# A hybrid decoder step: residue-ordered far queries and keys, four near value products, alternating sample buffers, new order at both ends

**Profiler page.** How to read it: one execution, slowest core, us unless ns; L and a number is a source line. 1 busy time by engine, 2 the same in 40 slices (tenths; PEclk the granted TensorE clock), 3 DMA queues, 4 the chain that set the end, 5 groups by cost and what they waited for, 6 DMA issues and landing times.

```text
span 631.0 us, 12218 instructions
## 1 busy us (share of the span) xinstructions
PE 605.3 (96%) x5009; PEld 560.9 (89%) x5009; DVE 314.7 (50%) x654; ACT 277.0 (44%) x560; POOL 95.2 (15%) x182
## 2 busy tenths in 40 slices
PE   7899999999999999999889999889999999999996
PEld 6899999988999999999778877669999999998774
DVE  3953113887325957555335545456737336246134
ACT  6854344577455233336244545455432432322131
POOL 2000100000013315656302422300000000010000
PEclk8999999999999999999969999999999999999999
DMA  8435533221148746776504524321343433252003
GB/s 291 149 102 203 176 123 102 68 68 32 37 132 271 229 155 217 232 226 189 167 33 132 191 70 131 123 73 63 109 132 104 131 119 114 70 169 68 1 2 134
DMA packets 58442, 81.04 MB, mean 128 GB/s; under 512 B 4601, under 2 KB 48177, under 8 KB 58130
## 3 DMA queue, kind: packets, MB, share of 16 engines
q1 hardware_dynamic: 49538, 54.54, 26.7%
q0 software_dynamic: 8848, 25.71, 13.1%
HBM read 72.99 MB, written 7.24 MB: 127 GB/s over the span
## 4 chain that ended last, share of the span: by engine, by line
PE 82%; DMA 6%; DVE 4%; ACT 3%; issue 2%; POOL 1%; POOLq 0%; SPq 0%; DVEq 0%; ACTq 0%
PE pj L769 19%; PE pj L770 18%; PE pj L771 18%; DMA ring<-in_cache_win_kv 2%; PE pt_bank L877 2%; PE ps L769 2%; PE po_bank L917 2%; PE ps L770 2%; PE ps L771 2%; PE ps L780 2%; DMA out<-stage 2%; PE ps L860 2%; PE po_bank L899 1%; PE ps L831 1%; PE ps L1137 1%
## 5 line engine op out<-in xcount | busy, mean ns | idle before, releaser
L769 PE MATMUL pj<-xh,w_hi 128*128 128x260 f32 x1024 | 295.0, 288 | 0.0
L770 PE MATMUL pj<-xh,w_lo 128*128 128x260 f32 x1024 | 290.0, 283 | 0.0
L771 PE MATMUL pj<-xl,w_hi 128*128 128x260 f32 x1024 | 289.8, 283 | 0.0
L769 PEld LDWEIGHTS pj<-xh,w_hi 128*128 128x128 f32 x1024 | 193.7, 189 | 5.1 <-issue 3.8
L770 PEld LDWEIGHTS pj<-xh,w_lo 128*128 128x128 f32 x1024 | 193.7, 189 | 0.2
L771 PEld LDWEIGHTS pj<-xl,w_hi 128*128 128x128 f32 x1024 | 193.7, 189 | 0.0
L1507 DVE TENSOR_TENSOR w_lo<-w_raw,w_hi 128x1024 fp32r<-128x1024 f32 x76 | 90.5, 1221 | 138.6 <-ACT w_hi L1172 138.5
L1172 ACT ACTIVATE w_hi<-w_raw 128x1024 fp32r<-128x1024 f32 x76 | 76.9, 1049 | 0.3 <-DMA w_raw<-in_w_proj_m 0.3
L1233 ACT ACTIVATE gate<-pj 128x260 f32<-128x260 f32 x44 | 17.0, 387 | 72.3 <-PE pj L771 72.3
L1233 ACT ACTIVATE region<-pj 128x260 f32<-128x260 f32 x44 | 17.0, 386 | 70.3 <-PE pj L771 70.1
L1290 ACT ACTIVATE work<-pt_bank 128x512 f32<-128x512 f32 (+3 forms) x40 | 21.3, 533 | 22.1 <-PE pt_bank L877 21.0
(11 more groups left out here) (340 smaller groups left out, 975.9 us busy)
## 6 DMA issues: line engine op xcount, KB each, us to landing
w_raw<-in_w_in SPq DMA_DIRECT2D x64, 512.0 KB, 4.2
ring<-in_cache_diff_kv POOLq DMA_DIRECT2D x32, 256.0 KB, 3.5
out<-stage SPq DMA_DIRECT2D x19, 256.0 KB
ring<-in_cache_mem_kv POOLq DMA_DIRECT2D x16, 256.0 KB, 3.8
w_raw<-in_w_out SPq DMA_DIRECT2D x8, 512.0 KB, 4.5
w_raw<-in_w_mem_kv SPq DMA_DIRECT2D x4, 512.0 KB, 8.1
region<-in_x_prompt SPq DMA_DIRECT2D x4, 512.0 KB, 10.0
q_all<-q_rows POOLq DMA_DIRECT2D x8, 256.0 KB, 3.7
```

Of the source, the lines that this page charges most:

```text
L769: pe.matmul(out, wh, mh, start=(i == 0), stop=False)
L770: pe.matmul(out, wl, mh, start=False, stop=False)
L771: last = pe.matmul(out, wh, ml, start=False, stop=(i == n - 1))
```

**Starting point.**

- median of 3 runs: 635.54 us (635.43 to 635.62)
- profiled execution: 632.77 us
- its span, first to last instruction: 631.0 us
- PE busy: 605.3 us (96%)
- PE weight loads busy: 560.9 us (89%)
- VectorE / ScalarE / GpSimd busy: 314.7 / 277.0 / 95.2 us
- mean granted TensorE clock: 0.988
- GpSimd's DMA queue (software): 25.71 MB
- SyncE's DMA queue (hardware): 54.54 MB

**Task.**

```python
h = rms_norm(x, g_norm) @ w_in            # 8192 columns, split among the branches
# A: differential attention, 4 heads;  M: cross attention into 256 memory rows, 4 heads
def dilated_group(q, k, v, q_idx, window, dil, slopes):          # B, three of these
    idx = q_idx[:, None] - dil * jnp.arange(window // dil + 1)[None, :]
    ...
    s = einsum(q, kg) * 64 ** -0.5 - slopes * (dil * j);  s = where(idx >= 0, s, NEG_INF)
    o = softmax(s) @ vg;  lse = m + log(den)
# groups (window, dilation): (128, 1), (512, 4), (2048, 16), merged by softmax of lse
p_x = (o_x * silu(z_x)) @ w_proj_x        # x in A, B, M
mixed = sum(sigmoid(gate_x) * p_x);  y = rms_norm(x + mixed @ w_out, g_final)
```

**Modification.**

- `evacuate_unit` writes queries and keys of groups 1 and 2 by residue: the first 512 columns of a row of `qbT` or `kbT` hold residues 0, 1, 2, 3, each of 128 tokens. ScalarE reads its bank with a step of 4 and writes four runs of 65 or 63. The eight sample columns are a second operation. `scores_pair` and the jobs of those groups read 128 neighbouring columns.
- `transposes` puts block 0 of a B unit at columns 128 to 255 and block 1 at 0 to 127, so that `values_pair` can serve two query ranges of one key block in one product (two runs of 32 columns). Four products replace six for group 0.
- Sample values have two sets of buffers: even samples `g_fin` (unused until the end) and a new tensor `narrow`, odd samples `ring`. `load_values(b)` waits for sample b-2 (b = 1: for the last scores; b = 0: for nothing) and has a semaphore for each set. Loading sample 0 is moved behind the last jobs' copies and the zeroing of `own_b`.
- At the start `low_scaled(3)` stands before `normalise_x(4)` on VectorE.
- At the end VectorE multiplies columns 0 to 511 by the gain beforehand, while PE works on the second half; ScalarE then scales them by the inverse root, VectorE does columns 512 to 1023 alone; and `final_norm(i-6)` comes before the residual addition of tile i, not after it.

```diff
+        narrow = sb("narrow", [128, 2, 512], f32, early)
...
+        wide_rows = [g_fin[:, :].rearrange("p (t c) -> p t c", t=2), ring[:, 0, :, :]]
+        slim_rows = [narrow, ring[:, 1, :, :]]
...
-                    srcs = [kbT[:, g, h, t:T:4] for h in range(2)] + [v[:, t:T:4] for v in vt]
+                    srcs = [kbT[:, g, h, 128 * t:128 * t + 128] for h in range(2)] + [v[:, t:T:4] for v in vt]
...
             def load_values(b):
-                if b == 0:
+                if b == 1:
                     pool.wait_ge(s_km, NK)
-                else:
-                    pool.wait_ge(s_spv, b)
+                elif b > 1:
+                    pool.wait_ge(s_spv, b - 1)
+                wide, slim, there = wide_rows[b % 2], slim_rows[b % 2], s_vr[b % 2]
...
-                        elif i == NK - 1:
-                            load_values(0)
...
             pool.memset(own_b, 0.0).then_inc(s_ownb, 1)
-            for b in range(1, NS):
+            for b in range(NS):
                 load_values(b)
...
-                        pe.matmul(S[:, 128 + 128 * g:256 + 128 * g], qbT[rows, g, hp, p:T:4], kbT[rows, g, hp, p:T:4],
+                        pe.matmul(S[:, 128 + 128 * g:256 + 128 * g], qbT[rows, g, hp, 128 * p:128 * p + 128],
+                                  kbT[rows, g, hp, 128 * p:128 * p + 128],
                                   start=True, stop=True)
...
-                order = [(1, p, 256, 0, 128), (2, p, 384, 0, 128), (0, 0, 0, 0, 64)]
-                for w in range(1, 4):
-                    order.append((0, w, 128, 32 * w, 32 * w + 32))
-                    if w > 1:
-                        order.append((0, w - 1, 0, 32 * w, 32 * w + 32))
+                order = [(1, p, 0, 128), (2, p, 0, 128)] + [(0, w, 32 * w, min(32 * w + 64, 128)) for w in range(4)]
...
+                        elif row < 3:
+                            rhs = P[:, q0:q0 + 320].rearrange("p (a c) -> p a c", a=2)[:, :, 0:32]
...
+                g, r = divmod(j - 8, 3)
+                if kind == "in" and g in (1, 2) and r < 2:
+                    j0, j1 = a // 4, min(b, T) // 4
+                    row = (qbT, kbT)[r][:, g, tile, :]
+                    last = act.activation(row[:, 0:T].rearrange("p (x y) -> p x y", x=4)[:, :, j0:j1],
+                                          pj_of(u)[:, 0:4 * (j1 - j0)].rearrange("p (y x) -> p x y", x=4), func)
+                    if b > T:
+                        last = act.activation(row[:, T:b], pj_of(u)[:, T - a:b - a], func)
+                    last.then_inc(s_ev, 1)
...
+                    act.wait_ge(s_yr, i - 4)
+                    act.wait_ge(s_yg, t + 1)
+                    act.activation(y_nat[0:r, t, 0:512], y_nat[0:r, t, 0:512], ACT.Copy,
+                                   scale=rstd[0:r, 8 + t:9 + t]).then_inc(s_yo[0], 1)
...
+            low_scaled(3)
             normalise_x(4)
-            low_scaled(3)
             split_x(3)
...
+                if i >= 6:
+                    final_norm(i - 6)
                 dve.wait_ge(s_po, i + 1)
...
-                if i >= 6:
-                    final_norm(i - 6)
```

More of the change, by code:

```diff
@@ L321, in build_kernel @@
         s_kr = [sem(f"ring_loaded{i}") for i in range(2)]
[L322 removed]
+        s_vr = [sem(f"sample_values_loaded{i}") for i in range(2)]
         s_pick = sem("pick_rounded")
@@ L356, in build_kernel @@
         s_ystd = sem("y_std")
-        s_yo = sem("y_normed")
+        s_yr = sem("y_rstd")
+        s_yg = sem("y_first_half_times_gain")
+        s_yo = [sem(f"y_half{i}_normed") for i in range(2)]
         s_yl = sem("residual_loaded")
@@ L651, in load_values @@
                                            max_val=cache_a.shape[0] - 1)
[L652 to L656, removed]
+                    pool.dma_start(wide[:, t, :], cache_a[bass.ds(page, 1), :, 1, :].rearrange("a p c -> (a p) c")).then_inc(there, 16)
+                pool.dma_start(slim[:, :, 0:256], cache_m[b, :, :, 1, :]).then_inc(there, 16)
+                pool.dma_start(slim[:, 0, 256:512], cache_1[b, :, 1, :]).then_inc(there, 16)
+                pool.dma_start(slim[0:64, 1, 256:512], cache_2[b, :, 0, 1, :]).then_inc(there, 16)
+                pool.dma_start(slim[64:80, 1, 256:512], cache_3[b, :, 0, 1, :]).then_inc(there, 16)
             def run_beside(n):
@@ L889, in values_pair @@
                     pe.wait_ge(s_ob, pair)
[L890 to L895 removed]
+                order = [(1, p, 0, 128), (2, p, 0, 128)] + [(0, w, 32 * w, min(32 * w + 64, 128)) for w in range(4)]
+                for i, (g, row, q0, q1) in enumerate(order):
                     for hh in range(2):
@@ L898, in values_pair @@
                         P = pt["B"][(u - 1 + hh) % 2]
-                        last = pe.matmul(po_bank[64 * hh:64 * hh + 64, 256 + q0:256 + q1], v_b[:, g, row, cols],
-                                         P[:, at + q0:at + q1], start=(i == 0), stop=(i == len(order) - 1))
+                        out, rhs = po_bank[64 * hh:64 * hh + 64, 256 + q0:256 + q1], P[:, q0:q1]
+                        if g:
+                            rhs = P[:, 128 + 128 * g:256 + 128 * g]
+                        elif row == 0:
+                            rhs = P[:, 128:192]
+                        elif row < 3:
+                            rhs = P[:, q0:q0 + 320].rearrange("p (a c) -> p a c", a=2)[:, :, 0:32]
+                            out = out.rearrange("p (a c) -> p a c", a=2)
+                        last = pe.matmul(out, v_b[:, g, row, cols], rhs, start=(i == 0), stop=(i == len(order) - 1))
                         if i == len(order) - 1:
@@ L1000, in sample_values @@
             def sample_values(b):
-                pe.wait_ge(s_vr, 96 * (b + 1))
+                wide, slim = wide_rows[b % 2], slim_rows[b % 2]
+                pe.wait_ge(s_vr[b % 2], 96 * (b // 2 + 1))
                 if b == 0:
@@ L1014, in sample_values @@
                     last = pe.matmul(pj[1][64 + 32 * t:96 + 32 * t, 256:512], own_b[0:r, own_of[t]],
-                                     ring[0:r, 1, t, 256:512], start=False, stop=end)
+                                     slim[0:r, t, 256:512], start=False, stop=end)
                 last.then_inc(s_spv, 1)
```

24 lines of the change are left out of this document (13 added, 11 removed).

**Effect.** New time over old: 0.9745, so faster.

The changed kernel takes 618.61 us (median of 4 runs, 614.30 to 619.66); the kernel before, run beside it, 635.48 (4 runs). The ratio is 0.9745, interval 0.9692 to 0.9798: faster by 16.9 us at the medians, where 18.5 were forecast. The profiled execution of after took 619.55 us, its span is 617.9; against that of before the span is 13.1 us shorter. The remaining 3.7 us of the median lie in which execution was profiled: before's was 2.7 us under its median, after's 0.9 over. So the terms have to be compared inside the traces, and there 5.4 us of the forecast are missing. In what follows "before" and "after" are the two kernels, and, as above, their profiled executions.

A forecast was written before the change was run, and what follows sets the result against it. PE was taken to bound the kernel, busy 605.3 of 631.0 us, so only less PE work or fewer waits help. Terms summed to 18.5 us, moving the median from 635.54 to 617.0; range 614.0 to 624.0.

The forecast's parts named there:

- start: At the start, exchanging low_scaled(3) and normalise_x(4) on VectorE lets PE go on sooner: 1.7 us, bounds 0.5 and 2.0.
- way in: Into attention BM: without sample 0's load beside it the store lands sooner and PE begins at 314.1; 3.4 us.
- clock: Behind the waits into attention BM, the clock stays at 1.00 instead of falling to 0.50: 3.0 us, bounds 0 and 3.0.
- sample 0 later: First sample visit: values loaded behind the last jobs arrive later, a new PE wait of 0 to 2 us; 0.7 charged.
- scores: Far scores in B: reading without a step saves 0.60 us a pair over seven pairs, 4.2 us.
- values: Values products in B: eight fewer narrow records a pair, 0.24 us in each of eight pairs, 1.9 us.
- sample waits: PE's three waits for samples' values: two buffer sets issue loads a visit sooner, all 4.5 us go, bounds 3.5 and 4.5.
- end: Last tile: earlier normalisation of the tile before and shared final multiplication save 0.5 us, bounds 0.2 to 1.0.
- ScalarE's stepped evacuations: ScalarE's evacuations, 16 stepped and 8 with a second operation: at most about 13 us more work, 0 on the path.
- The same 3.55 behind it: Into attention BM: after the store lands at 310.5, the chain to ScalarE's last copy still takes 3.55 us.
- Rival 1: Way into attention BM stays long: SyncE's weight halves hold the store, or the clock falls; gain 13.8, median 621.7, chance 0.22.
- About 0.8 and 1 us now remain, so I expect it to hold: Into attention BM: with only these short PE waits left the clock stays up, the premise of the 3.0 us gain.

The follow-up runs named there:

- s2: Changed kernel with only the queries of the far scores (groups 1 and 2) in token order, read with a step of 4; 617.69 us, ratio 0.9749.
- s4: Changed kernel with one set of buffers for the samples' values, each load waiting for the sample before; 619.93 us, ratio 0.9775.
- w1: Changed kernel with sample 0's values loaded ahead of the last jobs' copies, into the new buffers, without waiting; 617.80 us, ratio 0.9761.
- x3: x2 with matmuls that nothing reads in PE's two remaining waits on the way into attention BM; 612.65 us, ratio 0.9683.
- s1: Changed kernel with queries and keys of groups 1 and 2 in token order again, both read with a step of 4; 621.30 us, ratio 0.9791.
- s3: Changed kernel with the old values_pair and block order, group 0's values in six narrow products again; 618.68 us, ratio 0.9763.
- w4: Changed kernel with low_scaled(3) behind normalise_x(4) again; 619.29 us, ratio 0.9769.
- x1: Changed kernel with sample 0's load ahead of the last jobs' copies, waiting for the samples' last scores, and keys alone stepped; 620.87 us (one run).
- x2: w2 with the g_norm load issued ahead of the second memory row tile and first weights; 614.94 us, ratio 0.9705.
- w3: Changed kernel with 20 warm-up products of 70 columns instead of 11 of 128, to shift the instruction fetches; 618.15 us, ratio 0.9763.
- w2: Changed kernel with the last-but-two and last-but-one jobs staged in a free tensor, prod; 614.40 us, ratio 0.9709.
- x4: x3 with group 0's queries by residue too; 612.32 us, ratio 0.9663.

**Why the prediction held, and where not.**

| term | forecast us | in the traces us |
|---|---|---|
| start | 1.7 | 1.5 won, 2.2 lost ahead of it |
| attention A to the first store's issue (305 us) | 0 | 0.7 |
| way in | 3.4 | 1.7 |
| clock | 3.0 | 0.3 |
| sample 0 later | -0.7 | 0 |
| scores | 4.2 | 4.1 |
| values | 1.9 | 1.9 |
| sample waits (and what is left of the stretch) | 4.5 | 4.8 |
| end | 0.5 | 0.4 |
| sum | 18.5 | 13.1 |

The terms are rounded; the sum is the difference of the spans. Of the 0.7 in the second row, 0.5 is a wait of PE for VectorE at 300.3 us that before had and after had not. It is not the change's: s2, s4, w1 and x3 carry the change and show 0.34 to 0.48 us of it.

**Right, with their sizes.** Scores (1.24 to 0.65 us in the pair, s1), values (s3), sample waits (s4 for the cause), end, and ScalarE's stepped evacuations as free: 392 and 382 ns each against 386 without a step, the eight columns 171 ns. The start's 1.7 too: 1.54 in the trace, 1.75 by w4; what stood ahead of it there was not the change. One reading of the scores was off without touching the term: the pitch of 1.24/4 = 0.31 us holds the start of the group as well, and the stepped records behind the first stand 0.23 us apart.

**The way in: first half right, second a hidden variable.** The store landed at 309.98 where I had 310.5, for the reason given (x1). "The same 3.55 behind it" failed: an instruction fetch on one DMA engine made it 5.7. Without the fetch the last copy would have followed PE's last transposes and PE begun about 0.7 us behind 312.98, 0.4 us ahead of my 314.1. Rival 1 named the stores' side but not this cause. The term measured 1.7 of 3.4.

**The clock: price right, premise wrong.** "About 0.8 and 1 us now remain, so I expect it to hold" is the step that failed. In the profiled run the wait was 2.77 us. But even with 0.68 us before the scores and 0.40 to 0.99 before the samples' products the clock fell in five of six traces (s1, s4, w1, x2 and w3; not w2), and cost up to 3.0 us. One wait of 2.28 us at 27 us without a fall was no evidence for that place, and before's own clock, down since 315.7 us, had fallen 0.4 us into the second wait and not behind the sum of both. With no wait there it held in both traces. That filling is what does it rests on those two, on the narrow runs of x4 and on the mean clock of 0.992 to 0.995 in all twelve runs of x3 and x4. Why it held in w2 with the waits of w1 is not shown.

**Sample 0.** It arrived in time: no wait at the first visit, which PE reached at 326.64 us, 4.3 us later than I had it. In x3, where the way in had no wait and the clock held, PE came 7.8 us behind the first load's issue (312.00 to 319.83) and did not wait either, so the charge was too high in any case.

**From trace to median.** The forecast of 617.0 came within 1.6 us although the traces differ by only 13.1, because the profiled run of before was 2.7 us under its median, and adding a gain to it was safe only by luck. The clock goes with most of that spread. Of the 35 further runs of before on record, the eight with a mean granted clock of 0.981 or less took 634.3 to 636.4 us, the seventeen with 0.985 or more 629.5 to 634.8; their median clock is 0.984, and the profiled run had 0.988. An estimate from these: 0.004 of 631 us is 2.5 us. Which low-clock stretches make the difference only the profiled runs show; at the start and on the way into BM they last 0 to 10.2 us each.

The rule of the Trainium skill (SBUF — State Buffer, Door 1: The DMA port swizzle) by which a step of up to 4 float32 is free does not hold for TensorE's reads here: weights stepped, 322 ns a load instead of 186; either operand stepped, 0.23 us a pair of heads instead of 0.11. The same passage has every access that crosses to a new line of 16 bytes pay, and with a step of 4 float32 each one does; that half agrees, so the prediction, which took only the rule from it, had read it too simply. ScalarE's stepped reads of its bank cost nothing: 392 ns against 386 for 260 elements.

**What to carry over.**

Lay out what TensorE reads so that neighbours are neighbours, for weights and columns both: one stepped operand cost four fifths of what two did (0.46 to 0.49 of 0.59 us a pair), and ScalarE could make the new order for nothing while it evacuated. Where two staging buffers let PE wait for a store, give the last jobs a buffer that is free by then; and if short waits stay, fill them with matmuls that nothing reads, since here two waits of 0.7 and 1 us could cost 3 us of clock. Compare terms between like landmarks in two traces, not whole spans.

**What the runs showed of the hardware.**

- Instruction fetches go through the DMA engines beside the data: 39 packets of 16 KB for the 9890 records of PE and PEld, one for 254. The Trainium skill (Runtime: NRT & Kernel Launch, Instruction fetch mechanics) has blocks of 16 KiB and 256 instructions; the trace agrees. In the three traces where one fell into a store of 256 KB, the store took 4.1 to 4.4 us instead of 2.2 to 2.3, and in the changed kernels it comes at a place in the program that moves by some 3.7 us from trace to trace.
- A stepped float32 read is slow for the streamed side as well: with weights side by side and keys stepped, the loads stay at 195 ns but the pitch is 0.23 us. With both stepped, eight records took 1.23 us at a clock of 1.00 and at 0.50.
- At the start of the program a warm-up record with 128x128 weights took 0.22 us, with 70 columns as with 128.
